# Sixty-four weight units of the second block in 512-column matmuls, with VectorE adding the two PSUM halves

**Profiler page.** The page is one execution under the profiler, slowest core; times in us unless marked ns, Lnnn a source line. Parts: engine busy times, 40 slices in busy tenths (PEclk is TensorE's granted clock), DMA queues, the critical chain, the costliest instruction groups (busy, mean ns, idle before and its releaser), DMA issues.

```text
span 2768.1 us, 47948 instructions
## 1 busy us (share of the span) xinstructions
PE 2643.3 (95%) x20992; PEld 2397.8 (87%) x20992; DVE 1864.0 (67%) x2268; ACT 1082.6 (39%) x1255; POOL 1128.9 (41%) x612
## 2 busy tenths in 40 slices
PE   5689989999999999999999999999999999999997
PEld 2268877778999999999999899989988898999996
DVE  1248863267988888888887775576446874786454
ACT  1133422144434444343446443444334444444353
POOL 0293011013899999999991475862000000000001
PEclk7689989899999999999999999999999999999998
DMA  8967647676877777777765776775767665666664
GB/s 314 321 180 187 183 153 256 221 230 191 228 218 240 240 240 240 240 243 244 243 221 138 190 194 201 209 209 171 183 193 187 161 174 179 172 168 168 183 185 120
DMA packets 759185, 568.49 MB, mean 205 GB/s; under 512 B 46497, under 2 KB 645665, under 8 KB 758849
## 3 DMA queue, kind: packets, MB, share of 16 engines
q1 hardware_dynamic: 758976, 565.42, 69.7%
HBM read 563.29 MB, written 2.10 MB: 204 GB/s over the span
## 4 chain that ended last, share of the span: by engine, by line
PE 80%; DMA 6%; POOL 6%; DVE 5%; ACT 1%; issue 1%; SPq 1%; DVEq 0%; POOLq 0%
PE bank L785 15%; PE bank L768 9%; PE bank L769 9%; PE bank L772 9%; PE bank L788 8%; PE bank L752 5%; PE bank L754 5%; PE bank L753 5%; PE bank L1009 2%; DMA ada<-w_ada 2%; PE bank L741 2%; PE bank L821 2%; PE bank L822 2%; PE bank L823 2%; POOL prod_e L625 1%; POOL prod L625 1%
## 5 line engine op out<-in xcount | busy, mean ns | idle before, releaser
L1737 DVE TENSOR_TENSOR w_low<-ring,w_high 128x2048 fp32r<-128x2048 f32 x388 | 951.2, 2452 | 341.9 <-ACT w_high L1337 334.8
L1337 ACT ACTIVATE w_high<-ring 128x2048 fp32r<-128x2048 f32 x388 | 738.5, 1904 | 368.7 <-DMA ring<-w_in 127.6
L768 PE MATMUL bank<-acts,w_high 128*128 128x256 f32 x2400 | 586.4, 285 | 0.0
L769 PE MATMUL bank<-acts,w_high 128*128 128x256 f32 x2400 | 583.6, 283 | 0.0
L785 PE MATMUL bank<-acts,w_high 128*128 128x512 f32 (+1 forms) x2064 | 502.3, 396 | 11.1 <-DVE acts L1804 6.4
L768 PEld LDWEIGHTS bank<-acts,w_high 128*128 128x128 f32 x2400 | 461.6, 192 | 1.1 <-issue 0.2
L769 PEld LDWEIGHTS bank<-acts,w_high 128*128 128x128 f32 x2400 | 461.7, 192 | 0.0
L785 PEld LDWEIGHTS bank<-acts,w_high 128*128 128x128 f32 (+1 forms) x2064 | 382.7, 190 | 89.9 <-DVE acts L1804 6.5
L625 POOL TENSOR_SCALAR prod<-adf,cact 128x512 f32<-128x512 f32 x165 | 378.8, 2296 | 22.2 <-DMA adf<-w_ada 6.1
L639 POOL TENSOR_TENSOR sumf<-sqf 128x256 f32<-128x256 f32 x1 | 0.7, 743 | 789.7 <-ACT sqf L1718 789.7
L772 PE MATMUL bank<-acts,w_low 128*128 128x256 f32 x2400 | 312.4, 283 | 0.0
(11 more groups left out here) (457 smaller groups left out, 3711.2 us busy)
## 6 DMA issues: line engine op xcount, KB each, us to landing
ring<-w_in SPq DMA_DIRECT2D x182, 1024.0 KB, 5.8
ring<-w_up SPq DMA_DIRECT2D x88, 1024.0 KB, 5.9
ada<-w_ada SPq DMA_DIRECT2D x76, 1024.0 KB, 6.2
adf<-w_ada SPq DMA_DIRECT2D x44, 1024.0 KB, 8.1
ring<-w_down SPq DMA_DIRECT2D x44, 1024.0 KB, 6.4
ring<-w_out SPq DMA_DIRECT2D x16, 1024.0 KB, 6.0
adg<-w_ada SPq DMA_DIRECT2D x64, 256.0 KB, 5.6
ring<-w_mla SPq DMA_DIRECT2D x16, 1024.0 KB, 5.5
```

The source lines that it names most:

```text
L768: pe.matmul(o, wh[:, j], AH[:, j, :], start=j == 0, stop=False, skip_group_check=True)
L769: pe.matmul(o, wh[:, j], AL[:, j, :], start=False, stop=False, skip_group_check=True)
L1337: act.activation(WH[s][:, 0:WIDE[n]], ring[s][:, 0:WIDE[n]], ACT.Copy).then_inc(high_done, 1)
L1737: v.tensor_tensor(WL[s][:, 0:WIDE[n]], ring[s][:, 0:WIDE[n]], f32(WH[s][:, 0:WIDE[n]]), ALU.subtract)\
```

**Old kernel.**

- median of 3 runs: 2768.75 us (2760.07 to 2771.41)
- span of the profiled execution: 2768.1 us
- TensorE matmuls busy: 2643.3 us, 95%
- TensorE weight loads busy: 2397.8 us, 87%
- VectorE busy: 1864.0 us, 67%
- ScalarE busy: 1082.6 us, 39%
- GpSimd busy: 1128.9 us, 41%
- DMA: 568.49 MB, mean 205 GB/s
- chain that ended last, by engine: PE 80%, DMA 6%, POOL 6%, DVE 5%

**Computes.**

```python
def second_block(x, c, positions, w_ada, b_ada, g_pre, g_post, w_in, g_kv, w_kv_b, w_mla_proj, w_dil_proj, w_o):
    mod = jnp.einsum('bd,de->be', jax.nn.silu(c), w_ada[layer]) + b_ada[layer]
    shift, scale, gate = jnp.split(mod, 3, axis=-1)
    h = rms_norm(x, g_pre[layer]) * (1.0 + scale[:, None, :]) + shift[:, None, :]
    proj = jnp.einsum('bsd,de->bse', h, w_in[layer])
    q_mla, kv_a, z_mla, qkv_dil, z_dil, gl_mla, gl_dil = jnp.split(proj, IN_SPLITS, axis=-1)
    a = mla_branch(q_mla, kv_a, positions, g_kv[layer], w_kv_b[layer]) * jax.nn.silu(z_mla)
    y_mla = jnp.einsum('bse,ed->bsd', a, w_mla_proj[layer])
    bb = dilated_branch(qkv_dil, positions) * jax.nn.silu(z_dil)
    y_dil = jnp.einsum('bse,ed->bsd', bb, w_dil_proj[layer])
    merged = jax.nn.sigmoid(gl_mla) * y_mla + jax.nn.sigmoid(gl_dil) * y_dil
    out = jnp.einsum('bsd,de->bse', merged, w_o[layer])
    return x + gate[:, None, :] * rms_norm(out, g_post[layer])
```

**Patch.** All 64 units move from `std` to `paired`. In their place ScalarE no longer reads PSUM: VectorE adds the two halves of the bank with one `tensor_reduce` (128x256x2 in, 128x256 out) into the SBUF tile that ScalarE then works on, and frees the bank. ScalarE's sigmoid of the merge gates works in place on that tile; the exponential of the other gates reads it; the rotary swap copies from `qr` in SBUF. VectorE's last multiplication of a gate reads SBUF instead of PSUM. Two semaphores are new.

```diff
+        gate_open = sem("gate_open")
+        turned = sem("turned")
 # TensorE
-                        std(("mla", half, i, "qr"), 1)
+                        paired(("mla", half, i, "qr"), 1)
...
-                    std(("mla", half, i, "z0"), 1)
+                    paired(("mla", half, i, "z0"), 1)
...
-                    std(("mla", half, i, "z1"), 2)
+                    paired(("mla", half, i, "z1"), 2)
...
-                std(("gl", k), k % 4)
+                paired(("gl", k), k % 4)
...
-                    if key[2] < 6:
-                        paired(key, key[2] % 4)
-                    else:
-                        std(key, key[2] % 4)
+                    paired(key, key[2] % 4)
                 elif key[0] == "glz":
-                    std(key, key[1] % 2)
+                    paired(key, key[1] % 2)
 # ScalarE
+            def added(key, b):
+                ahead(UNIT[key] + 2)
+                act.wait_ge(bank_free[b], freed[UNIT[key]])
             def taken_qr(half, i):
-                unit("mla", half, i, "qr")
-                act.activation(qr[:, :], bank[1][:, 0:T], ACT.Copy)
+                added(("mla", half, i, "qr"), 1)
                 for r in range(0, P, 64):
-                    act.activation(rsw[r:r + 32, :], bank[1][r + 32:r + 64, 0:T], ACT.Copy)
-                    ins = act.activation(rsw[r + 32:r + 64, :], bank[1][r:r + 32, 0:T], ACT.Copy)
-                ins.then_inc(bank_free[1], 1)
+                    act.activation(rsw[r:r + 32, :], qr[r + 32:r + 64, :], ACT.Copy)
+                    ins = act.activation(rsw[r + 32:r + 64, :], qr[r:r + 32, :], ACT.Copy)
+                ins.then_inc(turned, 1)
             def gate(k):
-                unit("gl", k)
-                if k >= 6:
-                    act.wait_ge(sgl_free, k - 5)
-                act.activation(sgl[k // 2 % 3][:, k % 2, :], bank[k % 4][:, 0:T], ACT.Sigmoid).then_inc(bank_free[k % 4], 1)
+                added(("gl", k), k % 4)
+                o = sgl[k // 2 % 3][:, k % 2, :]
+                act.activation(o, o, ACT.Sigmoid).then_inc(gate_open, 1)
...
-                    unit("mla", half, i, "z0")
-                    act.activation(ez[:, 0, :], bank[1][:, 0:T], ACT.Exp, scale=-1.0).then_inc(act_to_dve, 1)
+                    added(("mla", half, i, "z0"), 1)
+                    act.activation(ez[:, 0, :], zs[:, 0, :], ACT.Exp, scale=-1.0).then_inc(act_to_dve, 1)
 # VectorE
+            def halves(key, b, o):
+                ahead(*key)
+                unit(*key)
+                both = bank[b][:, :].rearrange("p (a t) -> p t a", a=2)
+                v.tensor_reduce(o, both, AX.X, ALU.add).then_inc(bank_free[b], 1)
+                B.up(f"bank_free{b}")
+            def gated_sum(k):
+                if k >= 6:
+                    v.wait_ge(sgl_free, k - 5)
+                halves(("gl", k), k % 4, sgl[k // 2 % 3][:, k % 2, :])
             def turned_qr(half, i):
-                ahead("mla", half, i, "qr")
-                raw_tile(1)
+                halves(("mla", half, i, "qr"), 1, qr[:, :])
+                v.wait_ge(turned, B.up("turned"))
                 seq(rotate(qr[:, :], cosM[:, :], sinM[:, :], rsw[:, :]))
...
-                    ahead("mla", half, i, "z0")
-                    unit("mla", half, i, "z0")
+                    halves(("mla", half, i, "z0"), 1, zs[:, 0, :])
                     from_act()
                     opened(ez[:, 0, :])
-                    v.tensor_tensor(zs[:, 0, :], bank[1][:, 0:T], ez[:, 0, :], ALU.mult).then_inc(bank_free[1], 1)
-                    B.up("bank_free1")
+                    seq(v.tensor_tensor(zs[:, 0, :], zs[:, 0, :], ez[:, 0, :], ALU.mult))
...
             for k in range(16):
-                ahead("gl", k)
-                if k:
-                    raw_tile(k % 4)
+                if k < 15:
+                    gated_sum(k + 1)
+                v.wait_ge(gate_open, k + 1)
                 v.tensor_tensor(Y[:, k, :], Y[:, k, :], sgl[k // 2 % 3][:, k % 2, :], ALU.mult).then_inc(sgl_free, 1)
```

More of the change, by code:

```diff
@@ L1261, in _ @@
                 if half:
-                    std(("gl", 0), 0)
+                    paired(("gl", 0), 0)
                 else:
-                    std(("mla", 1, 0, "qr"), 1)
+                    paired(("mla", 1, 0, "qr"), 1)
                 mixed()
@@ L1642, in _ @@
                                        accum_out=small[:, 4 * h + 3:4 * h + 4]).then_inc(act_to_dve, 1)
-                    unit("mla", half, i, "z1")
-                    act.activation(ez[:, 1, :], bank[2][:, 0:T], ACT.Exp, scale=-1.0).then_inc(act_to_dve, 1)
+                    added(("mla", half, i, "z1"), 2)
+                    act.activation(ez[:, 1, :], zs[:, 1, :], ACT.Exp, scale=-1.0).then_inc(act_to_dve, 1)
                     for h in range(2):
@@ L1695, in _ @@
                     _, i, n = key
-                    unit(*key)
                     if n < 6:
+                        unit(*key)
                         dst = (kd, qd)[n % 2]
@@ L1700, in _ @@
                     else:
-                        act.activation(ez[:, 0, :], bank[n % 4][:, 0:T], ACT.Exp, scale=-1.0).then_inc(act_to_dve, 1)
+                        added(key, n % 4)
+                        act.activation(ez[:, 0, :], zs[:, 0, :], ACT.Exp, scale=-1.0).then_inc(act_to_dve, 1)
                 elif key[0] == "glz":
                     k = key[1]
[L1704 to L1708, removed]
+                    added(key, k % 2)
+                    o = sgz[k // 2 % 3][:, k % 2, :]
+                    act.activation(o, o, ACT.Sigmoid).then_inc(gate_open, 1)
                 elif key[1] >= 6:
@@ L2356, in _ @@
                             .then_inc(dve_to_pe, 1)
-                    ahead("mla", half, i, "z1")
-                    unit("mla", half, i, "z1")
+                    halves(("mla", half, i, "z1"), 2, zs[:, 1, :])
                     from_act()
                     opened(ez[:, 1, :])
-                    v.tensor_tensor(zs[:, 1, :], bank[2][:, 0:T], ez[:, 1, :], ALU.mult).then_inc(bank_free[2], 1)
-                    B.up("bank_free2")
-                    v.wait_ge(bank_free[2], B.at("bank_free2") + 1)
+                    seq(v.tensor_tensor(zs[:, 1, :], zs[:, 1, :], ez[:, 1, :], ALU.mult))
                     for h in range(2):
@@ L2368, in _ @@
                 if half:
-                    ahead("gl", 0)
-                    raw_tile(0)
+                    gated_sum(0)
                 else:
@@ L2452, in _ @@
                     else:
-                        unit(*key)
+                        halves(key, n % 4, zs[:, 0, :])
                         from_act()
                         opened(ez[:, 0, :])
[L2456 to L2459, removed]
+                        seq(v.tensor_tensor(zs[:, 0, :], zs[:, 0, :], ez[:, 0, :], ALU.mult))
                 elif key[0] == "glz":
-                    B.up(f"bank_free{key[1] % 2}")
+                    k = key[1]
+                    if k >= 6:
+                        v.wait_ge(sgl_free, 16 + k // 2 - 2)
+                    halves(key, k % 2, sgz[k // 2 % 3][:, k % 2, :])
                 elif key[0] == "dproj":
@@ L2467, in _ @@
                     unit(*key)
-                    for b in range(2):
-                        v.wait_ge(bank_free[b], B.at(f"bank_free{b}") + (1 if k >= 6 else 0))
+                    v.wait_ge(gate_open, 16 + 2 * k + 2)
                     o = slice(512 * k, 512 * k + 512)
```

**Effect.** The edit hardly moved the run time (+0.32%).

| | before | after |
|---|---|---|
| median of 20 runs | 2768.98 us (2760.07 to 2773.47) | 2777.37 us (2765.76 to 2790.25) |
| ratio to before, 95% interval | | 1.0032 [1.0019, 1.0045] |
| span of the profiled execution | 2768.1 us | 2765.3 us |
| mean granted clock in it | 0.965 | 0.969 |
| TensorE matmuls busy in it | 2643.3 us, 95%, 20992 matmuls | 2623.2 us, 95%, 19968 matmuls |

The change cost 8.4 us where a gain of 11 us was forecast. The profiled execution is one of the shortest of the changed kernel, so its span says little; its stages have to be read one by one.

What follows compares the result with a forecast made beforehand. TensorE was taken to bound the kernel where the change acts. From 2768.75 us, less 13 us saved, plus 4 us for VectorE's sum in the MLA heads, came about 2759, lowered to 2758 us for slack; range 2749 to 2770.

Steps and rivals of the forecast that it cites:

- TensorE's saving: In all 64 units: a paired unit takes 5.56 us instead of 5.77, saving 0.21 us each, 13 us in all.
- The hand-over outside the MLA heads: In merge gates and, it thought, dilated heads: VectorE's extra 0.7 us or so a unit hides behind TensorE, costing nothing.
- The hand-over in the MLA heads: In the MLA heads: VectorE's sum doesn't quite hide and stands in two chains, costing 4 us minus little.
- The softmax term: In the MLA heads: TensorE's waits for the probabilities grow by 0.4 us in each of 8 groups.
- The projections' term: At the starts of the 2 MLA projections: TensorE's wait for the mixed tile grows by 0.7 us each.
- The strongest way to the other side: All 16 MLA and dilated head groups: softmax delayed 2 us each beyond slack, 32 against 13, 2788 us; slower got 0.10.

**Why the prediction was wrong.**

The forecast was 2758 us, 11 below the kernel before, most likely within 0.5% of it, in a range of 2749 to 2770. Measured were 2777.37 us, 0.32% slower [0.19%, 0.45%], outside the range. That this too is within 0.5% is no merit of the forecast's sum, which missed by 19 us: it has the wrong sign.

**The main cause.** The change computes a unit of weights in 32 matmuls, 16 of them wide, instead of 48 narrow ones, and VectorE adds the two halves of the result before ScalarE may go on: the hand-over. In the MLA part (from the first key result to the last MLA projection) the hand-over made TensorE wait 13.1 us more than before (19.5 instead of 6.4), and the 24 wide units there saved only 4.8 us, an estimate of 0.2 us each. The MLA part grew from 453.6 to 461.9 us in one trace and to 465.1 in another; the gates and the dilated heads behind it gave back 4.6 and 3.0 us. With the hand-over alone, on narrow matmuls, the kernel took 2790.37 us beside 2770.74; with the wide matmuls alone, the hand-over and with it one of the three products left out, 2764.03 beside 2765.81; with only the MLA units put back, 2759.86 beside 2765.81. The first is 0.73% slower, clear of the noise; the other two are not clear of it.

**TensorE's saving: right.** The forecast took 0.21 us a unit from a wide unit of the output projection, 5.56 us against 5.77 for a narrow one. The changed merge gates ran at 5.56 us a unit. With the wide matmuls alone the stretch behind the MLA part went from 711.9 to 704.3 us, 7.6 us for 40 units or 0.19 us each, with the granted clock at 1.00 throughout in both.

On this point the Trainium skill, "TensorE: Matmul & The Clock Gate", section "Wait — 56ns, not 53.3ns?", gives a start-to-start time of columns over 2.4 GHz plus about 2.5 ns a matmul; an estimate from that page is 2.5 ns for each of 1024 dropped matmuls, 2.6 us in all. The trace does not agree: 228 ns for 512 columns against 240 for two of 256, 12 ns for each matmul dropped, where every matmul has a weight load of its own (748 loads beside 749 matmuls); the measurement decides.

**The hand-over outside the MLA heads: nearly right.** VectorE's sum was to hide behind TensorE there. It cost about 3 us: behind the MLA part the change took 707.3 us, the wide matmuls alone 704.3. One place shows 2.0 us of it, the last dilated head, where TensorE waited for ScalarE's copy of the probabilities, which now stands behind a sigmoid that waits for VectorE.

**The hand-over in the MLA heads: the step that failed.** It was priced as the sum's own length in two chains, 0.4 us for each of 8 softmaxes and 0.7 us at the start of each of 2 rounds of projections, taken as 4 us (the terms add up to 4.6). TensorE's waits grew by 13.1 us. The softmax term was about right: the wait for the probabilities went from 0.9 to 3.3 us (5.5 in the second trace). The projections' term was mis-sized: the waits at their starts, for the mixed tile (the heads' output) and for a bank that VectorE had not emptied, went from 3.4 to 7.7 us, up by 4.3 and not by 1.4. The largest term was missing: six of the eight pairs waited for the low part of the weights of their keys and values, 6.4 us in all where it had been 0.2 (3.8 us that the profile puts down to `w_low`, and 2.6 at the first pair, where TensorE started 0.11 us after VectorE had ended that low part).

The reason is not the sum's 0.68 us but what waits for it. ScalarE used to take a unit from PSUM by itself, while VectorE still made the low part of the weights (2.29 us). Now the sum stands behind that work on VectorE, and ScalarE's exponential, the copy of the probabilities and the rounding of the next weights stand behind the sum. In front of the exponentials of the 16 gates ScalarE waited for VectorE's sum every time, 56.0 us in all; before it waited there three times, 4.3 us. At the last pair of heads the exponential waited 2.96 us, and the next rounding began 3.99 us after VectorE's low part began, instead of 0.88. That rounding feeds the next low part, and so the two engines take turns where they had overlapped.

At the first projections, counted from the start of the MLA part, TensorE was there after 195.0 us instead of 193.0 and could start after 201.4 instead of 196.1. So it came 2.1 us later in spite of the shorter units in front, and VectorE's mixed tile came 5.3 us later.

The Trainium skill, "TensorE: Matmul & The Clock Gate", section "Architectural detail: the array is 16× 32×32, not 1× 128×128", states that ScalarE and VectorE are strictly first in, first out. The trace agrees: the rounding, which needed nothing of the sum, began only after the exponential that had waited 2.96 us for it.

**Which unit.** Neither the rotary queries nor the gates alone. With the rotary queries put back the kernel took 2774.87 us and waited 14.8 us in the MLA part, with the gates put back 2769.45 us and 12.2 us, with both 2759.86 us and 5.2 us, all beside 2765.81 us. The waits for `w_low` at the later pairs needed both: with either put back they fell from 3.8 us to 0.2 or nothing.

**The clock: a term that the forecast did not have.** In a second trace of the changed kernel the mean granted clock of an 8 us stretch fell to 0.79 twice in the second half of the MLA part, that is to the lower of its two levels (1.2 of 2.4 GHz) for a part of the stretch, once behind a wait of 2.08 us for the probabilities and once behind two of 1.05 and 1.07 us; before it stayed at 1.00 there. The lost clock in the MLA part (one less the granted clock, summed over the time) was 5.1 us before, 3.4 and 8.5 us in the two traces of the changed kernel, 13.7 with the hand-over alone. So a wait may cost a second time, but in the first trace a wait of 1.62 us at the same place did not. At an equal mean clock the change costs 5.9 us; the mean clock is set mostly in the first 1488 us, which the change leaves as they were (66.6 to 83.6 us of lost clock there in eight traces), and a lower mean clock of the changed kernel is not shown.

The Trainium skill, "TensorE: Matmul & The Clock Gate", section "What's actually happening", has it that "the default state is throttled, and activity releases the throttle"; the trace agrees as far as these falls, to 0.79, lie behind waits of about 2 us.

**The strongest way to the other side** was named, a softmax delayed beyond its slack, but with 2 us at each of 16 head groups, 2788 us. It came in the MLA heads, where 2.4 of the 13.1 us are the softmax's (4.6 of 12.1 in the second trace) and the rest lies mostly in the weights and the projections; in the dilated heads TensorE never waited for the probabilities that VectorE makes.

**Open.** With the wide matmuls alone the stages gained 9.9 us in the trace, but the median only 1.8 us, at a mean clock of 0.9667 against 0.9689, a difference clear of the noise; at an equal clock of 0.966 the gain is 7 us. Whether the wide matmuls bring that lower clock was not settled: with 40 wide units, all outside the MLA part, the clock was 0.9684, and the lost clock in the MLA part was the same 5.1 us with and without wide matmuls in the one trace of each. The loss with the hand-over on narrow matmuls shows that they are not needed for the change's cost.

**What to carry to other kernels.**

When a step moves from one in-order engine to another, don't price the step by its length: list what stands behind the new wait on the engine that gave the work away, above all the work that feeds the bottleneck, and what the taking engine has in front of it. A saving on the bottleneck pays only where the other engines have slack in that stage; here it paid behind the MLA heads and was lost in them, so the change had better been made for the 40 units outside. That kernel took 2759.86 us beside 2765.81, ratio 0.9983 [0.9965, 1.0001], a gain that is likely but not clear of the noise. Where single runs scatter by more than the effect, compare stages inside the traces.

**What the runs showed of the hardware that was not expected.**

- 128x256 and 128x512 matmuls back to back took 120 and 228 ns at a granted clock of 1.00: at the same number of columns each matmul dropped saved 12 ns. Whether that is a cost of the matmul or of its weight load, no run here separates: the loads were busy for 89.87 of 90 us in the narrow merge gates and for 80.10 in the wide ones.
- The part of the program that no kernel here changes, up to the first key result, took between 1482.9 and 1499.3 us in eight traces. That spread of 16 us is larger than the effect of the change, and the lost clock in the first 1488 us varies by as much, from 66.6 to 83.6 us. The whole span moved by 1.8 to 2.4 us for 0.001 of the mean granted clock in all kernels of 12 runs and more.
- A wait of TensorE could cost a second time through the granted clock. At the first MLA projections, before the change, the wait was 3.13 us and the lost clock at and behind it 1.7 us; after it, 6.36 and 3.4 us. Behind shorter waits, 1 to 2 us, the clock fell in some traces and not in others.
